# Both layers of the first block in one program block: x added by TensorE, the first norm on ScalarE and GpSimd

**Profile.** How to read it: one execution, slowest core, us unless ns; L and a number is a source line. 1 busy time by engine, 2 the same in 40 slices (tenths; PEclk the granted TensorE clock), 3 DMA queues, 4 the chain that set the end, 5 groups by cost and what they waited for, 6 DMA issues and landing times. The chain is left out here.

```text
span 3417.8 us, 25077 instructions
## 1 busy us (share of the span) xinstructions
PE 2513.3 (74%) x7868; PEld 1409.4 (41%) x7868; DVE 2169.2 (63%) x5160; ACT 457.4 (13%) x1350; POOL 1318.3 (39%) x1084
## 2 busy tenths in 40 slices
PE   5786196599959469972567888887866768888876
PEld 2343154377345448431434333343333433333332
DVE  1439745856656766657867767777526377777774
ACT  0210011100002100000111111111112111111111
POOL 0000023645634555634734445454300054444442
PEclk8888597599979579986678999999988889999998
DMA  6655264789977689977858999999850199999996
GB/s 252 250 201 196 85 233 154 271 330 393 349 260 258 217 281 390 391 297 285 277 166 330 419 417 419 419 421 421 372 195 25 43 401 419 419 419 421 421 421 286
DMA packets 248920, 1044.63 MB, mean 306 GB/s; under 512 B 20518, under 2 KB 53398, under 8 KB 176852
## 3 DMA queue, kind: packets, MB, share of 16 engines
q0 software_dynamic: 147456, 805.37, 59.6%
q1 hardware_dynamic: 93584, 222.23, 17.6%
q10 hardware_dynamic: 7748, 15.43, 1.3%
HBM read 1040.23 MB, written 2.72 MB: 305 GB/s over the span
## 5 line engine op out<-in xcount | busy, mean ns | idle before, releaser
L1173 POOL DMA_INDIRECT sb_beside_slots<-in_peer_uv,sb_beside_chosen x512 | 591.6, 1156 | 616.9 <-issue 308.5
L1146 DVE SCALAR_TENSOR_TENSOR sb_beside_slots<-sb_beside_slots,sb_beside_H 128x1024 f32<-128x1024 f32 x256 | 312.7, 1223 | 236.9 <-DMA sb_beside_slots<-in_peer_uv,sb_beside_chosen 234.9
L1165 DVE SCALAR_TENSOR_TENSOR sb_xc<-sb_beside_slots,sb_beside_small,sb_xc 128x1024 f32<-128x1024 f32 x254 | 325.6, 1282 | 3.5 <-DMA sb_beside_slots<-in_peer_uv,sb_beside_chosen 1.5
L174 PE MATMUL psum<-sb_f_arena,sb_f_ring 128*128 128x256 f32 (+1 forms) x1344 | 297.6, 385 | 5.5 <-issue 5.5
L174 PEld LDWEIGHTS psum<-sb_f_arena,sb_f_ring 128*128 128x128 f32 (+1 forms) x1344 | 252.8, 189 | 50.1 <-issue 7.6
L174 PE MATMUL psum<-sb_f_ring,sb_f_arena 128*128 128x512 f32 (+2 forms) x448 | 195.6, 599 | 5.7 <-DVE sb_f_arena L1672 5.7
L1079 PE MATMUL psum<-sb_latents_ring,sb_latents_scores 128*128 128x512 f32 x304 | 147.8, 638 | 48.4 <-ACT sb_latents_scores L1037 48.4
L1079 PE MATMUL psum<-sb_last_ring,sb_last_scores 128*128 128x512 f32 x276 | 135.5, 640 | 51.2 <-ACT sb_last_scores L1037 51.2
L1079 PE MATMUL psum<-sb_beside_slots,sb_latents_scores 128*128 128x512 f32 x288 | 145.2, 652 | 30.8 <-ACT sb_latents_scores L1037 30.8
L1915 PE MATMUL psum<-sb_f_ring,sb_f_arena 128*128 128x512 f32 x384 | 165.1, 592 | 0.0
L935 POOL DMA_INDIRECT sb_latents_ring<-in_peer_uv,sb_latents_scores x76 | 91.9, 1209 | 127.1 <-PE psum L1079 86.8
(11 more groups left out here) (494 smaller groups left out, 4738.4 us busy)
## 6 DMA issues: line engine op xcount, KB each, us to landing
sb_f_ring<-in_w_ff SPq DMA_DIRECT2D x32, 2048.0 KB, 12.8
sb_context_ring<-in_ada_w SPq DMA_DIRECT2D x24, 2048.0 KB, 9.5
sb_f_ring<-in_w_in SPq DMA_DIRECT2D x8, 2048.0 KB, 12.8
sb_f_ring<-in_w_in SPq DMA_DIRECT2D x6, 1904.0 KB, 17.3
sb_context_ring<-in_peer_w_q SPq DMA_DIRECT2D x8, 1024.0 KB, 7.8
sb_beside_slots<-in_peer_uv,sb_beside_chosen POOLq DMA_INDIRECT x512, 6.4
sb_f_ring<-in_w_out SPq DMA_DIRECT2D x4, 2048.0 KB, 8.0
sb_latents_ring<-in_peer_w_q SPq DMA_DIRECT2D x8, 1024.0 KB, 25.4
```

The costliest lines, as they stand in the source:

```text
L174: last = e.matmul(out, a, b, start=(i == 0), stop=(i == len(terms) - 1))
L1146: e.scalar_tensor_tensor(out=self.u_slot[s % 4], in0=self.u_slot[s % 4], scalar=1.0, in1=self.H[:, s // (PH * TOPK), :], op0=ALU.mult, op1 ...
L1165: e.scalar_tensor_tensor(out=acc, in0=row, scalar=wn, in1=acc, op0=ALU.mult, op1=ALU.add).then_inc(self.added, 1)
L1173: return e.indirect_dma_start(out=to, out_offset=None, in_=self.table, in_offset=bass.IndirectOffsetOnAxis(ap=at, axis=0), element_offset= ...
```

**Timings so far.**

| | before |
|---|---|
| time, median of 3 | 3413.68 us (3407.22 to 3416.61) |
| the profiled execution, its time and span | 3419.62 us, 3417.8 us |
| mean granted TensorE clock | 0.859 |
| PE busy | 2513.3 us (74%) |
| DVE busy | 2169.2 us (63%) |
| ACT busy | 457.4 us (13%) |
| POOL busy | 1318.3 us (39%) |
| one 128x1024 pass of ACT (the first norm's square) | 1.06 us |
| DMA | 1044.63 MB, mean 306 GB/s |

**Task.**

```python
def first_block(x, w_in, b_if, conv_qk, m_norm, ...):
    for l in range(DEPTH):
        h = rmsnorm(x, norm_mix[l])
        proj = jnp.einsum('bsd,de->bse', h, w_in[l]).astype(jnp.float32)
        ...
        qk = jax.nn.silu(causal_conv(jnp.concatenate([m_q, m_k], axis=-1), conv_qk[l]))
        ...
        y_m = mlstm(...)
        y_b = moba(...)
        y_n = nsa(...)
        mix = jnp.concatenate([y_m, y_b, y_n], axis=-1).astype(x.dtype)
        x = x + jnp.einsum('bse,ed->bsd', mix, w_out[l])
        h = rmsnorm(x, norm_ffn[l])
        u = jnp.square(jax.nn.relu(jnp.einsum('bsd,df->bsf', h, w_ff1[l])))
        x = x + jnp.einsum('bsf,fd->bsd', u, w_ff2[l])
    return x
```

```python
def peer_block(hb, w_q, sub_keys, u_tab, v_tab):
    ...
    u = u_tab[expert]
    act = jax.nn.gelu(jnp.einsum('nhkd,nd->nhk', u, hb).astype(jnp.float32))
    w = (g * act).astype(hb.dtype)
    return jnp.einsum('nhk,nhkd->nd', w, v_tab[expert])
```

**Modification.** Both layers share one program block and one order of accumulators, so no barrier stands between them. The ring goes on over the layers' border: the second layer's first weights are loaded as the first layer's last products free their slots. The second layer's parameters are fetched during the first layer's ff1, and their transposes ("cols") run in front of its fourth ff2 chunk, copied out by ScalarE. TensorE adds x itself: four products of the identity with x start the accumulators of ff2. The last ff2 chunk goes tile by tile, so that tile 0 is complete first. ScalarE squares the accumulators, copies them to x, scales the rows and the transposed columns; GpSimd does both steps of the first norm's factor, tile by tile. VectorE's 28 beside steps after the first layer's ff1 are now 18, a mark for GpSimd, and 10.

```diff
+def first_order():
+    order = [("hT", 0), ("hT", 1)] + [("qk", i) for i in range(4)] + ["gate", ("nat", 0), "o", "v", "M", "cn", ("nat", 1), "s0", "s1", ("nat", 2)]
...
-    order += [("fT", t) for t in range(NT)] + [("ff1", c) for c in range(8)] + ["accA", "accB"]
-    st = Stage(nc, sems, psum, order)
+    order += [("fT", t) for t in range(NT)] + [("ff1", c) for c in range(8)]
+    named = lambda l, names: [(l, name) for name in names]
+    both = named(0, ["cols"]) + named(0, order) + named(1, ["cols"]) + named(0, ["accA", "accB"])
+    return both + named(1, order) + named(1, ["accA", "accB"])
...
+def first_blocks(nc, sems, psum, sb, A, C, x, beside):
+
+
+    stage = Stage(nc, sems, psum, first_order())
+    loaded, blocks = stage.flags(3), []
+    for l in range(DEPTH):
+        blocks.append(first_block(stage, loaded, blocks, sb, A, C, x, beside, l))
+
...
+    stage.run(sync, scalar, vector, gpsimd, tensor)
+
+
+def first_block(stage, loaded, blocks, sb, A, C, x, beside, l):
+    ident = C("ident")
+    w_in, w_out, w1, w2 = (A[n][l].rearrange("(k p) n -> p k n", p=P) for n in ("w_in", "w_out", "w_ff1", "w_ff2"))
+    units = [(f, t) for f in range(3) for t in range(NT)]
+    st = Layer(stage, l)
+    gone = blocks[l - 1] if l else None
     par, dve, act_step, sumsq, var, rstd, hn_ready, conv_ready, tanh_ready, qk_ready, a_ready, l_ready = st.flags(12)
     m_ready, n_ready, em_ready, a_masked, w_ready, cb_ready, gt_ready, hid_ready = st.flags(8)
     qa_ready, qb_ready, qc_ready = st.flags(3)
     ksq_ready, p_low, p_exp, pc_ready, mx_ready, exped, y_ready, squared, ff2_done, g_ready = st.flags(10)
-    loaded = st.flags(3)
+    copied, pool_step = st.flags(2)
+    last = l == DEPTH - 1
+    accs = ("accA", "accB")
...
+    def released(i):
+        used = plan[i][3]
+        if used[0] != "ff2":
+            return st.computed(used)
+        return (ff2_done, used[1] + 1) if used[1] < 7 else st.computed("accB")
 
     def sync(e):
         for i, (name, view, src, _) in enumerate(plan):
             if i >= 3:
-                used = plan[i - 3][3]
-                if used[0] == "ff2":
-                    e.wait_ge(ff2_done, used[1] + 1)
-                else:
-                    e.wait_ge(*st.computed(used))
-            e.dma_start(view(sb["ring"][i % 3]), src).then_inc(loaded[i % 3], 16)
-        e.nop()
-
-    def scalar(e):
+                e.wait_ge(*released(i - 3))
+            elif gone:
+                e.wait_ge(*gone.released(n_plan + i - 3))
+            e.dma_start(view(sb["ring"][slot_of[name] % 3]), src).then_inc(loaded[slot_of[name] % 3], 16)
+        if last:
+            e.nop()
...
+    def columns(e):
+        pc = st.pair("cols")[:, 0, 0:64].rearrange("p (k r) -> p k r", r=8)
+        e.wait_ge(*st.computed("cols"))
+        e.activation(cols[:, 0:4, 0:7], pc[:, 0:4, 0:7], ACT.Copy).then_inc(copied, 1)
+        e.activation(cols[:, 4:8, 0:6], pc[:, 4:8, 0:6], ACT.Copy).then_inc(copied, 1)
+        e.activation(peT, st.pair("cols")[:, 0, 64:96], ACT.Copy).then_inc(*st.empties("cols"))
+
+    def scalar(e):
+        if not gone:
+            parameters(e)
+        by_bank = lambda a, t: a[:, t, :].rearrange("p (b n) -> p b n", b=2)
         for t in range(NT):
-            e.activation(hn[:, t, :], x[:, t, :], ACT.Square, accum_out=ss1[:, t:t + 1]).then_inc(sumsq, 1)
+            if gone:
+                e.wait_ge(*gone.st.computed(accs[t]))
+                e.activation(by_bank(hn, t), gone.st.pair(accs[t])[:, :, :], ACT.Square, accum_out=ss1[:, t:t + 1]).then_inc(sumsq, 1)
+                e.activation(by_bank(x, t), gone.st.pair(accs[t])[:, :, :], ACT.Copy).then_inc(*gone.st.empties(accs[t]))
+            else:
+                e.activation(hn[:, t, :], x[:, t, :], ACT.Square, accum_out=ss1[:, t:t + 1]).then_inc(sumsq, 1)
+        if not gone:
+            columns(e)
+        for t in range(NT):
+            if gone:
+                e.wait_ge(*gone.st.emptied(accs[t]))
+            e.wait_ge(rstd, t + 1)
+            e.activation(hn[:, t, :], x[:, t, :], ACT.Copy, scale=rs1[:, t:t + 1]).then_inc(hn_ready, 1)
+        e.wait_ge(*st.emptied("cols"))
+        for t in range(NT):
+            e.wait_ge(*st.computed(("hT", t)))
+            turned = flat(st.pair(("hT", t)), "p b (k n) -> p (b k) n", k=4)
+            for k in range(KT):
+                done = e.activation(hT[:, k, t * P:(t + 1) * P], turned[:, k, :], ACT.Copy, scale=cols[:, k, 4:5])
+            done.then_inc(*st.empties(("hT", t)))
...
+        if not last:
+            blocks[l + 1].parameters(e)
...
+        if not last:
+            blocks[l + 1].columns(e)
+        else:
+            for t in range(NT):
+                e.wait_ge(*st.computed(accs[t]))
+                e.activation(by_bank(x, t), st.pair(accs[t])[:, :, :], ACT.Copy).then_inc(*st.empties(accs[t]))
 
     def vector(e):
         own = Tally(dve)
+        if gone:
+            e.wait_ge(gone.squared, 8)
         e.memset(QKp[:, :, 0:3], 0.0).then_inc(*own.up())
         e.memset(v_aug[:, :, :, MD:MD + 1], 1.0).then_inc(*own.up())
...
-        def norm_to_T(ss, rs_, turn, name, gain):
-            e.wait_ge(sumsq, 2 * turn)
-            rms_rows(e, rs_, ss, D).then_inc(var, 1)
-            beside.mark((l, 0 if turn == 1 else 5))
...
-        norm_to_T(ss1, rs1, 1, "hT", 4)
+        e.wait_ge(*own.now)
...
-        beside.vector(e, 28 if l == 0 else 18)
-        e.wait_ge(ff2_done, 8)
-        for t, acc in enumerate(("accA", "accB")):
-            xv = x[:, t, :].rearrange("p (b n) -> p b n", b=2)
-            e.tensor_tensor(xv, xv, st.pair(acc)[:, :, :], ALU.add).then_inc(*own.up())
+        beside.vector(e, 18)
+        if not last:
+            beside.mark((l + 1, 0))
+            beside.vector(e, 10)
 
     def gpsimd(e):
         pairs = lambda g0, g1: (rs3[:, :, g0:g1], C("m05")[:, 0:NT * (g1 - g0)].rearrange("p (t g) -> p t g", t=NT))
         plain = lambda r, n: (r, C("m05")[0:r.shape[0], 0:n])
-        for turn, (r, power) in enumerate((plain(rs1, NT), pairs(0, 8), pairs(12, NG), plain(ssm, 8), plain(kss, 1), plain(rs2, NT))):
-            beside.gpsimd(e, beside.marks[l, turn] + 1)
+        beside.gpsimd(e, beside.marks[l, 0] + 1 if gone else 0)
+        for t in range(NT):
+            e.wait_ge(sumsq, t + 1)
+            e.tensor_scalar(rs1[:, t:t + 1], ss1[:, t:t + 1], 1.0 / D, EPS, ALU.mult, ALU.add).then_inc(pool_step, 1)
+            e.wait_ge(pool_step, t + 1)
+            e.tensor_tensor(rs1[:, t:t + 1], rs1[:, t:t + 1], C("m05")[:, 0:1], ALU.pow).then_inc(rstd, 1)
+        for turn, (r, power) in enumerate((pairs(0, 8), pairs(12, NG), plain(ssm, 8), plain(kss, 1), plain(rs2, NT))):
+            beside.gpsimd(e, beside.marks[l, turn + 1] + 1)
             e.wait_ge(var, turn + 1)
             e.tensor_tensor(r, r, power, ALU.pow).then_inc(rstd, 1)
-        beside.gpsimd(e, beside.at_vector + 1)
+        if last:
+            beside.gpsimd(e, beside.at_vector + 1)
+
+    def column_group(e):
+        if st.later("cols"):
+            e.wait_ge(*st.freed("cols"))
+        ps = st.pair("cols")
+        pc = ps[:, 0, 0:64].rearrange("p (k r) -> p k r", r=8)
+        e.wait_ge(par, 160)
+        for k in range(KT):
+            n = 7 if k < 4 else 6
+            flip(e, pc[:, k, 0:n], rows[0:n, k * P:(k + 1) * P], ident)
+        flip(e, ps[:, 0, 64:96], pe_rows[0:32, :], ident).then_inc(st.mm, 1)
...
+        if not gone:
+            column_group(e)
...
-        acc = [claim("accA"), claim("accB")]
+        acc = [claim(name) for name in accs]
+        for t in range(NT):
+            for half in range(2):
+                e.matmul(acc[t][:, half, :], ident, x[:, t, half * 512:(half + 1) * 512], start=True, stop=False)
         for c in range(8):
             w = weights_of(("ff2", c))
             e.wait_ge(*landed(("ff2", c)))
             e.wait_ge(squared, c + 1)
-            for f in range(4):
-                for t in range(NT):
-                    for half in range(2):
-                        done = e.matmul(acc[t][:, half, :], u_part[c][:, f * S + t * P:f * S + (t + 1) * P], w[:, f, half * 512:(half + 1) * 512], start=(c == 0 and f == 0), stop=(c == 7 and f == 3))
-            done.then_inc(ff2_done, 1)
-
-    st.run(sync, scalar, vector, gpsimd, tensor)
+            if c == 3 and not last:
+                blocks[l + 1].column_group(e)
+            for f, t in [(f, t) for f in range(4) for t in range(NT)] if c < 7 else [(f, t) for t in range(NT) for f in range(4)]:
+                for half in range(2):
+                    done = e.matmul(acc[t][:, half, :], u_part[c][:, f * S + t * P:f * S + (t + 1) * P], w[:, f, half * 512:(half + 1) * 512], start=False, stop=(c == 7 and f == 3))
+                if c == 7 and f == 3:
+                    done.then_inc(st.mm, 1)
+            if c < 7:
+                done.then_inc(ff2_done, 1)
+
```

(91 more changed lines are left out.)

**Outcome.** Change in run time: -0.31%.

The changed kernel takes 3402.06 us (median of 8 runs, 3395.38 to 3407.1) against 3413.22 us before (8 runs). The ratio is 0.9969, 95% interval 0.9957 to 0.9981: 11 us faster, where 22 were forecast. The profiled execution took a span of 3405.3 us.

The account below looks back on a forecast made before the run. A chain bound the border between the layers. An operand some 25 us earlier, less 3.5 us for x in the second layer, plus 1.3 given back, less about 1 for the first layer's start: about -22 us, 3391 us, range 3370 to 3405.

Parts of the forecast that it names:

- TensorE's restart: At the layers' border: the second layer's first projection starts near 946 us, 39 us earlier, with 9.5 us of work left.
- The wait at M: At the second layer's mask product: TensorE, restarted earlier, waits about 15 us for an operand that VectorE supplies.
- the ten steps: Beside steps on VectorE ahead of the second layer's convolution: they run from about 944 to 975 us after GpSimd's norm.
- VectorE's way from the stall to M's operand: Second layer, after GpSimd's norm until about 939 us: convolution from 975, mask product's operand near 1036, some 25 us earlier.
- The 18 steps ahead of the ten: VectorE's first beside steps after the first layer's ff1: at 4.0 us each they end near 917 us.
- the stretch from the convolution to M's operand: Second layer on VectorE: 66 us before, near 61 (975 to 1036) with some waits for loads gone.
- What x costs: TensorE adding x by identity products: 8 more records per layer at 0.43 us, 3.5 us per layer.
- the column group: Parameter transposes moved ahead of the border into the first layer: they cost TensorE 1.0 us.
- its start: The first layer's start on TensorE: it moves by about +1 us.
- the saving at the end: End of the second layer: 1.3 us given back of its two additions' 2.3 us.

**Why the prediction was half right: the new wait was foreseen, its length was not.**

**The cause.** The change shortened TensorE's gap between the layers by 43.9 us (53.5 to 9.6) and the kernel by only 11 us (3413.22 to 3402.06 us). The next point at which TensorE needs VectorE is the mask product M, and TensorE waits there for 21.7 us, where before it did not wait. VectorE reaches the second layer's convolution, from which M's operand follows, only 42.7 us after the last product, because ten steps of the beside stream (the context tokens' expert work) stand ahead of it and because VectorE starves for 17.3 us in them: GpSimd, which issues their gathers, issued none between 923.1 and 942.1 us while it waited with the norm. With those ten steps left for a later part M came 21.8 us nearer to the last product and had no wait, but the rest of the program took 31 us longer, and the kernel was about as fast (ratio to before 0.9956 against the change's 0.9969). With GpSimd issuing four more steps' gathers before the norm, and nothing else changed, M came 11.8 us nearer and the kernel took 3388.47 us, ratio 0.9923. With the norm put after all 28 steps TensorE restarted 26.1 us later, but nothing stalled, and the kernel was as fast, ratio 0.9965.

**TensorE's restart: right.** It was forecast for 946 us, 39 earlier than before, from 9.5 us of work, most of it ScalarE's, after the last product. It came at 949.5, 9.6 us after a last product that ended at 939.9; the forecast had that end 3.8 us too early. Of those, 2.5 us are a start of the whole first block that was later in the profile after (column transposes at 423.1 us against 420.5), the rest is the slower start of the first layer.

**The wait at M and its cause: right in kind.** The prediction said that most of the restart's gain is not the end's, that GpSimd would sit at its norm until about 939 us without gathers, and that VectorE's ten steps would run from about 944 to 975. GpSimd issued again from 942.1; one of the ten steps had run before the stall, and the other nine ran from 948.5 to 982.5. TensorE was to wait about 15 us (the prediction's own times give 13) and waited 21.7.

**The step that failed: VectorE's way from the stall to M's operand, too short in two terms.** M's operand was to come at 1036 us, 25 earlier; it came at 1048.2, and M's product 14.4 earlier. Counted from the end of the last product, the operand was to come after about 100 us and M came after 108.0.

Of these 8 us about 4 are the ten steps, which ended 42.7 us after the last product and not 39. They had been given 31 us, 3.1 each, without a row for it; the row that the prediction used for the steps ahead of them gave 4.0 each, and at 4.0 ten steps from 944 end at 984. The nine behind the stall took 34.1 us, 3.8 each. The 18 steps ahead of the ten took longer too: they were to end near 917 us and ended at 927.8, 4.5 us each. GpSimd was then still waiting for the squares of the last product, which held it until 942.1.

The other 4 are the stretch from the convolution to M's operand: the prediction shortened it from 66 to 61 us for waits for loads that should have gone, but it measured 65.6 (982.6 to 1048.2). VectorE had no wait for weight loads in it that could go. 14 beside steps run in this stretch, before as after, and every wait of VectorE in it that the profile shows is for a gather of theirs: 12.4 us before and 11.9 after, with DMA busy 0.93 and 0.94 of 1000 to 1050 us. In the profiles of the kernel before, the changed one and its four variants the stretch is between 63.7 and 67.0 us.

**What x costs.** 3.5 us per layer were forecast and 3.6 measured. From M to the second layer's last product the kernel lost 4.8 us where 3.5 had been counted, and the saving at the end was 0.7 us and not 1.3: 1.9 us more. Not all of the 4.8 is x. 1.75 us of it are M's eight records, which ran at the lower clock behind the wait (3.74 us against 1.99). In the variants with a wait at M (four gathers ahead of the norm, and loads held back) the stretch took 429.0 and 429.6 us, in the two without one (ten steps left for later, and the norm after 28 steps) 425.0 and 426.7, and 425.6 before; what beyond the 1.75 us makes this difference was not traced. The first layer as a whole was forecast at +5.5 us (3.5 for x, 1.0 for the column group, 1 for its start) and measured +5.7.

**The sum.** The forecast was -22 us, the measured medians are 11.2 us apart: 8 us of the shortfall lie before M, 2 behind it, and what is left is the scatter between runs. The range, 3370 to 3405 us, held 3402.06 by 3 us, and faster was the forecast side, but the size forecast was twice the measured one. A gain of over 0.3% had been given 0.88; the measured 0.31% (0.19% to 0.43%) stands on that line, so that it came out is partly luck.

**The loads ahead of the border** were not what slowed VectorE. With them held back until the last product, M came 4.5 us later and not earlier, and the ratio was 0.9977.

What stays open: why the first 18 beside steps behind ff1 took 81.8 us in the changed kernel and 74.8 before. With the loads held back they took 79.9, so by these single profiles the early loads are a small part of it.

**What to carry to other kernels.**

An engine's gap closed is worth only its way to the next point where it needs another engine: take that engine's chain, with everything that stands ahead of it in program order, and the slack at that point (here 1 us) before counting any gain. An engine that feeds another by gathers should have issued enough of them before it turns to a wait; here four steps' gathers, moved ahead of four instructions of under 1 us each and their waits, took 0.0046 off the ratio, where the whole change had taken 0.0031 (the two are not clearly apart). Background work that was hidden in a gap is not hidden any more when the gap is closed: its price (here some 30 us for ten steps) turned up at both places where it was put.

**What the runs showed of the hardware that was not expected.**

The ten beside steps cost about the same at the border and some 800 us later. Left for later, they gave a first block that was 30 us shorter (21.8 us of that up to M; 3.8 lie in the first layer, ahead of the edit, and are scatter) and a rest of the program that was 31 us longer. VectorE's own work in a step is 1.23 + 1.28 = 2.5 us, so ten are 25 us; the remainder is, by estimate, waiting for gathers.

TensorE's clock was at its lower level behind the new wait, and also behind the wait of 4.2 us. The stretch in which M's eight records run, in the changed kernel:

```profile
1047.90:1051.50 3.60, 3.60 (x9) 2.73 (x10) 3.50 (x10) 0.00 (x0) 0.70 (x1) 0.50 0.76 272
```

in the kernel with the gathers ahead of the norm, and the stretch ahead of its wait:

```profile
1015.00:1026.00 11.00, 11.00 (x26) 4.57 (x24) 7.61 (x12) 6.22 (x6) 8.88 (x6) 1.00 1.02 393
1030.40:1034.00 3.60, 3.60 (x10) 2.74 (x11) 3.50 (x10) 0.00 (x0) 0.75 (x1) 0.50 0.96 389
```

The granted clock (the column ahead of the DMA share) was 0.50, the lower of the two levels, 1.2 GHz, right behind both waits, and 1.00, 2.4 GHz, ahead of the shorter one. The eight records took 3.74 and 3.75 us there, and 1.99 where TensorE had been busy up to them. So the wait at M costs its own length and at least 1.75 us for these records.
